# Eight gate units projected one head earlier in a two-layer decoder trunk

### Which function is being tuned?

```python
for l in range(DEPTH):
    h = rms_norm(x, norm_pre[l])
    u = h @ w_in[l]
    (a_q, a_k, a_v, a_z, b_q, b_kv, b_kr, b_z,
     c_q, c_k, c_v, c_z, g) = jnp.split(u, split_points, axis=-1)
    ...
    oa = diff_attention(a_q, a_k, a_v, lam, rel_bias)       # mixer a, 4 heads, two maps each
    ...
    ob = mla_attention(q_nope, q_rope, k_nope, k_rope, v_m) # mixer b, 8 heads
    oc = sliding_window_attention(c_q, c_k, c_v, sw_sinks[l], rel_bias)
    gates = jax.nn.sigmoid(g).reshape(B, S, N_BRANCHES, D_MODEL)
    y = (gates[:, :, 0] * ((oa * jax.nn.silu(a_z)) @ w_br_a[l])
         + gates[:, :, 1] * ((ob * jax.nn.silu(b_z)) @ w_br_b[l])
         + gates[:, :, 2] * ((oc * jax.nn.silu(c_z)) @ w_br_c[l]))
    ...
```

### What was edited?

The first eight gate units of mixer b stand behind the last query and key units in the last head of mixer a. In the first head of mixer b they are gone, its other units are in another order (the next head's query units ahead of the value units), and the table that says how many units are due after each job is shorter.

```diff
@@ UNITS
-    ("a", 3): four("bq", 0) + four("bk", 0),
-    ("b", 0): eight("bz", 0) + four("bv", 0) + four("bq", 1) + four("bk", 1),
+    ("a", 3): four("bq", 0) + four("bk", 0) + eight("bz", 0),
+    ("b", 0): four("bq", 1) + four("bv", 0) + four("bk", 1),
@@ spread()
                 k = n - NA
-                due = (1, 2, 4, 6, 9, 12, 14, 16, 17, 18, 19, 20)[min(k, 11)] if p == len(pieces(JOBS[n])) - 1 else done
+                due = (1, 2, 3, 4, 6, 8, 9, 10, 11, 12)[min(k, 9)] if p == len(pieces(JOBS[n])) - 1 else done
```

### Where does the old version spend its time?

How to read it: one execution, slowest core, us unless ns; L and a number is a source line. 1 busy time by engine, 2 the same in 40 slices (tenths; PEclk the granted TensorE clock), 3 DMA queues, 4 the chain that set the end, 5 groups by cost and what they waited for, 6 DMA issues and landing times.

```text
span 2644.4 us, 50788 instructions; the slowest of 8 cores (2608.2 to 2644.4 us)
## 1 busy us (share of the span) xinstructions
PE 2196.8 (83%) x15114; PEld 1154.5 (44%) x15114; DVE 1343.8 (51%) x3010; ACT 1350.3 (51%) x2942; POOL 1081.3 (41%) x1930
## 2 busy tenths in 40 slices
PE   0699998867769879998877999977777787999898
PEld 0245555535446334443333555545445532444343
DVE  2334666556764552223562566664777356222255
ACT  3145776667766632222443567665777565222243
POOL 3114544445244014553671545435444510455343
PEclk9877998878789889999998999877978898999999
DMA  9735888678997965672864687885998696477244
GB/s 215 112 61 95 142 129 131 122 129 147 172 154 102 160 100 52 69 76 82 176 174 68 95 133 125 139 147 98 148 169 149 128 154 125 37 77 80 63 139 141
DMA packets 970948, 318.52 MB, mean 120 GB/s; under 512 B 925580, under 2 KB 954680, under 8 KB 970296
## 3 DMA queue, kind: packets, MB, share of 16 engines
q1 hardware_dynamic: 828432, 264.52, 52.3%
q0 software_dynamic: 140672, 49.16, 18.3%
q10 hardware_dynamic: 1576, 1.59, 0.3%
HBM read 137.81 MB, written 25.18 MB: 62 GB/s over the span
## 4 chain that ended last, share of the span: by engine, by line
PE 59%; SPq 11%; issue 7%; DMA 7%; DVE 6%; POOL 6%; ACT 4%; POOLq 0%; DVEq 0%; ACTq 0%
PE ps L596 13%; PE ps L670 7%; PE ps L603 6%; SPq L1618 6%; DMA arena<-arena 6%; PE ps L760 6%; PE ps L791 5%; PE ps L683 4%; PE ps L642 3%; PE ps L615 3%; DVE arena L1072 3%; PE ps L764 3%; PE ps L676 2%; PE ps L739 2%; PE ps L690 2%
## 5 line engine op out<-in xcount | busy, mean ns | idle before, releaser
L1072 DVE TENSOR_SCALAR_CACHE_REDUCE arena<-ps 128x1024 f32<-128x1024 f32 (+7 forms) x512 | 497.6, 988 | 441.5 <-PE ps L764 224.0
L760 PE MATMUL ps<-arena 96*128 96x512 bf16 (+7 forms) x1280 | 395.6, 385 | 140.0 <-DVE arena L1072 134.1
L924 ACT ACTIVATE arena<-arena 128x1152 bf16<-128x1152 f32 (+15 forms) x256 | 306.3, 1197 | 146.8 <-DMA arena<-arena 84.9
L596 PE MATMUL ps<-arena 128*128 128x512 bf16 x1536 | 366.4, 382 | 14.7 <-SPq L568 14.7
L918 ACT ACTIVATE arena<-arena 128x1152 bf16<-128x1152 f32 (+15 forms) x256 | 306.0, 1197 | 107.9 <-DVE arena L1072 103.1
L1251 DVE SCALAR_TENSOR_TENSOR arena<-arena,ps 128x512 f32<-128x512 f32 x192 | 131.9, 687 | 385.0 <-ACT arena L975 381.9
L975 ACT ACTIVATE arena<-ps 128x512 f32<-128x512 f32 x192 | 114.7, 597 | 415.7 <-PE ps L603 415.7
L1072 DVE TENSOR_SCALAR_CACHE_REDUCE arena<-ps,arena 128x128 f32<-128x128 f32 (+7 forms) x256 | 208.1, 816 | 139.2 <-PE ps L764 65.5
L1400 POOL TENSOR_TENSOR arena<-arena 128x512 f32<-128x512 f32 x96 | 121.9, 1270 | 318.2 <-ACT arena L863 318.1
L596 PEld LDWEIGHTS ps<-arena 128*128 128x128 bf16 x1536 | 150.9, 98 | 198.1 <-issue 19.1
L683 PE MATMUL ps<-arena 128*128 128x256 bf16 x1536 | 201.4, 290 | 43.2 <-DMA arena<-w_in 22.2
(11 more groups left out here) (186 smaller groups left out, 3622.8 us busy)
## 6 DMA issues: line engine op xcount, KB each, us to landing
arena<-w_in POOLq DMA_DIRECT2D x68, 256.0 KB, 7.2
arena<-x SPq DMA_DIRECT2D x32, 512.0 KB, 10.7
arena<-arena SPq DMA_TRANSPOSE x716, 3.7
x_scr<-arena SPq DMA_DIRECT2D x16, 512.0 KB, 3.1
arena<-x_scr SPq DMA_DIRECT2D x16, 512.0 KB, 4.3
out<-arena SPq DMA_DIRECT2D x16, 512.0 KB, 3.1
u_scr<-arena SPq DMA_DIRECT2D x14, 512.0 KB, 3.7
arena<-u_scr SPq DMA_DIRECT2D x14, 512.0 KB, 7.4
```

Of the source, the lines that this page charges most:

```text
L596: pe.matmul(PS(pg), WG[wb][:, kc, br, :], hT[:, kc, tb * 512:(tb + 1) * 512], start=kc == 0, stop=kc == 7)
L760: mm = pe.matmul(ps[:, 0:b - a], q, kr[hd % 2][p0:p0 + K, a:b], start=True, stop=True)
L924: act.activation(out=PB[slot4(n)][:, 0:N], in_=SB[s_slots(n)[0]][:, 0:N], func=AF.Exp, scale=-1.0, bias=mn[:, 4 * (n % 4) + last:4 * (n % ...
L1072: dve.tensor_scalar(out=buf[:, c0:c0 + w], in0=PSP((pair + 2 * p) % 4)[:, 0:w], scalar1=0.0, scalar2=start, op0=ALU.add, op1=ALU.min, accu ...
```

### How fast was the old version?

| | before |
|---|---|
| time, median of 3 | 2632.37 us |
| the profiled execution's own time | 2646.02 us |
| its span on the slowest core (core 0) | 2644.4 us |
| spans of the 8 cores | 2608.2 to 2644.4 us |
| PE busy | 2196.8 us (83%) |
| DVE busy | 1343.8 us (51%) |
| ACT busy | 1350.3 us (51%) |
| POOL busy | 1081.3 us (41%) |
| mean granted TensorE clock, die 0 and die 1 | 0.910, 0.916 |
| share of the chain that ended last: PE, SyncE queue, issue, DMA, DVE, POOL, ACT | 59%, 11%, 7%, 7%, 6%, 6%, 4% |

### Did it help?

Faster: a run takes 1.1% less time than it did.

The kernel after takes 2603.82 us, the median of 4 runs (2601.65 to 2604.49), against 2632.33 us before: a ratio of 0.9893, 95% interval 0.9876 to 0.991. That is 28.5 us less, where 11 us less had been forecast, and it lies 2.2 us under the range.

A forecast was written before the change was run, and what follows sets the result against it. No engine was taken as full; a chain of scores, eviction, exponentials, transposes and products runs there. A gain of 18 less a cost of 12 gives 6 us a layer, 12 in two: 2621 us, from 2606 to 2635.

The forecast's parts named there:

- The price in the last head of the first mixer: First mixer's last head: eight added gate units lengthen it by 15.3 - 4 = 11 us, 12 us with some at low clock.
- waits for VectorE: First mixer's last head: TensorE waits about 2.0 us per pair of jobs; the added units fill about 4 us of this.
- The gain in the second mixer's first head: Second mixer's first head: without the gate units it takes about 41 us instead of 58.6 us, 18 us less.
- VectorE's stop of 6.2 us: Second mixer's first head: VectorE waits for GpSimd's last first-mixer u, which starts late as gate passes queue ahead of it.
- The head after: Head behind the second mixer's first, holding four gate units, 43.6 us: no change to it enters the forecast sum.
- The way to the other side: GpSimd's gate passes delay query units and last u: one head saves only 8 us, the other grows 15; 2646 us.

### Why was the prediction wrong?

What counts first: the change made the kernel 28.5 us faster (ratio 0.9893) because eight gate units a layer, 15.3 us of TensorE time, cost the last head of the first mixer 3.8 us only, while the first head of the second mixer became 16.4 us shorter and the head behind it 2.7 us. These are medians of the 8 cores, and each length runs between the same instructions in both kernels. That is 15.3 us a layer, 31 us in two, beside the 28.5 us measured. The forecast had 12 us, 18 us and nothing, so 6 us a layer (2632.4 - 12 is 2620.4, and 2621 was written; eight units at the two prices that it names are 15.3 and 26.6 us and not "15 to 20"; the sum used 15.3).

**The price in the last head of the first mixer: this step failed.** The prediction took 15.3 us of TensorE work, let 4 us of it fall into waits for VectorE, and put the rest, with some of it at the low clock, at 12 us. The waits were sized right: TensorE's idle time fell from 11.1 to 7.1 us between the first query unit of that head and the first scores of the next one. What was missed is that the added work changes the clock of all the work around it. Before, the granted clock changed between its two levels, 1.2 and 2.4 GHz, with a mean of 0.80 over the last 34 us of the head, while TensorE stopped for about 2 us in each pair of jobs; after, the mean was 0.95 over these 34 us, and 1.00 from the first gate unit on. TensorE's busy time grew by about 8 us for 15.3 us of added work. With the gate matmuls done once more in that head by TensorE alone, and nothing else changed, the head grew by 4.8 us and the clock stood at 1.00 as well; with seven eighths of them cut from the kernel after, it shrank by 4.4 us and the clock fell to 0.80. What in TensorE's work decides the level was not isolated. This term is 8.2 us of the 9.3 us by which a layer's sum was off (12 against 3.8 us); the head after adds 2.7 us, and the second head takes 1.6 us back.

The Trainium skill, in "TensorE: Matmul & The Clock Gate", section "A second HAM failure mode: psum-queue depth-cycling", describes a kernel whose TensorE idles briefly and often between groups of matmuls and whose clock oscillates between the two levels for that. This case's trace agrees: waits of 2.2 us and less, and a mean clock of 0.80 until gate matmuls filled part of them.

**The gain in the second mixer's first head: near in size, by luck, and wrong in part of its cause.** The forecast was 18 us less, the runs show 16.4 us less between the first scores of the head and the first query unit of the next one; from the head's first unit on, as the prediction counted, it went from 58.6 to 40.8 us, where 41 was forecast. It was argued that the gate units' absence gives it all, and with it an end to VectorE's stop of 6.2 us for the last u of the first mixer (its normalised and gated output, which GpSimd makes in 10.9 us), since the gate passes were queued ahead of that u. With the gate passes taken out of the kernel before, that stop was still 6.2 us and the kernel took 2632.9 us, the same time; with the gate units moved but the other units in their old places, it was 6.8 us. What held the u back were the next head's first two query units, which GpSimd handles ahead of it: with the units in their old places GpSimd stood idle for 10.9 us until they were projected. The diff puts these units at the head's first jobs. The prediction put the worth of that at nothing: this step failed too. Of the 16.4 us, 10.6 us come from the gate units' leaving and 5.8 us from the earlier places, with which VectorE waits 0.2 us. The kernel that moves the gate units and leaves the others in their old places took 2621.5 us, just the forecast time, but by errors that cancel: the first mixer's last head grew by 3.0 us and not by 12, the second mixer's first head shrank by 10.6 us and not by 18. From there to the change, only by the places, it is another 17.7 us; the lengths of the heads show 7.2 us a layer of it, 14 us (5.8 and 2.2 us less, 0.8 us more in the first mixer's last head). The rest is not accounted for.

**Why one cut alone gave little.** The prediction named both gate matmuls and gate passes and did not say for which of them the head waits. Each gate unit has two parts that run side by side in the second mixer's head: two units in 3.66 us of matmuls with scores between them, and 2.75 us a unit on GpSimd. With seven eighths of the matmuls cut from the kernel before, the head became 2.5 us shorter; with GpSimd's passes and ScalarE's copies cut, 0.8 us; with both parts gone, 10.6 us. So the two are not worth a sum. That each part hides the other is the likely reason, and not the only one: with the thin matmuls TensorE's mean clock in that head fell from 0.76 to 0.68.

**The head after.** It was forecast to stay; it is 2.7 us shorter (42.7 to 40.0 us), and 42.2 us with the other units in their old places, so most of that belongs to the places too. By which wait it comes was not isolated: in layer 0, on the slowest core of each, ScalarE's waits there for transposes are 5.0 us instead of 11.5 us, and those for VectorE 4.9 us instead of 2.2 us.

**The way to the other side.** The prediction feared that GpSimd would be busy with the gate passes and the u of the head's first half when the early query units come, so that ScalarE stops for a buffer and the last u is late as well. The first half came true in a small way: ScalarE's copies of query units waited 6.5 us for GpSimd, where it had been 3.6 us. The second did not, since the query passes were over when the last u's inputs were there: it began 26.1 us behind the head's first scores instead of 43.0 us.

### What carries over to other kernels?

Where TensorE's granted clock alternates and its idle time comes in short waits, price added TensorE work by what a run or a neighbouring stretch with more work shows, not by the sum of its matmuls: here 15.3 us cost 3.8 to 4.8 us, and taking 13.4 us away gave 4.4 us. A unit that occupies two engines side by side may free its stretch only when both parts leave it, so a test that cuts one part can find next to nothing (2.5 and 0.8 us here, against 10.6 us), and a cut of matmuls can take the clock down as well. In an engine that works in order, look at what stands ahead of the late piece and what that waits for, not only at how busy the engine is: two small units that come late held GpSimd idle for 10.9 us and moved a stop of 6.8 us to VectorE.

### What was not expected of the hardware?

More work gave a faster clock over the whole stretch. The matmuls that were there already ran so much faster that of 128 more, at 1.91 us for 16, only about 8 us were seen in TensorE's busy time, and over the whole program the same 15114 matmuls had 21 us less of busy time as the median of the cores (2177 to 2156 us). The other side of it was seen too: where the gate units left, the mean clock fell from 0.76 to 0.72, so the matmuls that are left there have more of the lower level than before; what that costs was not isolated. The work need not be packed: with the gate units spread over ten jobs instead of five, the clock from the head's first query unit on was 0.92 against 0.91, and that part of the head was no longer (57.1 against 58.7 us).
